# Spreading the paged-decode beats over the units of prompt attention by their key blocks

**Trace summary.** How to read it: one execution, slowest core, us unless ns; L and a number is a source line. 1 busy time by engine, 2 the same in 40 slices (tenths; PEclk the granted TensorE clock), 3 DMA queues, 4 the chain that set the end, 5 groups by cost and what they waited for, 6 DMA issues and landing times.

```text
span 1414.4 us, 24197 instructions
## 1 busy us (share of the span) xinstructions
PE 1252.0 (89%) x9261; PEld 891.3 (63%) x9261; DVE 625.7 (44%) x1464; ACT 367.6 (26%) x756; POOL 123.0 (9%) x288
## 2 busy tenths in 40 slices
PE   6999997999999899987777878999896499999986
PEld 5666875667678788664455545455453387887852
DVE  4001316435364646465867766375525312121117
ACT  4021201211222224234554554222122011111113
POOL 4400000000000002020000000100000111111022
PEclk9999998999999999999898999999998599999998
DMA  8811001010020106669898899999970699999837
GB/s 256 287 52 31 30 30 45 31 43 19 3 90 2 61 0 225 202 240 321 283 314 280 287 303 334 345 324 334 306 251 19 198 312 301 296 300 298 277 127 293
DMA packets 158308, 274.03 MB, mean 194 GB/s; under 512 B 13448, under 2 KB 72752, under 8 KB 158208
## 3 DMA queue, kind: packets, MB, share of 16 engines
q1 hardware_dynamic: 139776, 217.46, 46.0%
q0 software_dynamic: 11648, 38.39, 7.7%
q10 hardware_dynamic: 6784, 16.85, 3.3%
HBM read 235.55 MB, written 37.09 MB: 193 GB/s over the span
## 4 chain that ended last, share of the span: by engine, by line
PE 71%; DVE 13%; SPq 5%; issue 4%; DMA 3%; ACT 3%; another core or an unknown queue 0%; POOL 0%; DVEq 0%; ACTq 0%; POOLq 0%
PE bank L1085 16%; PE bank L1088 13%; PE bank L1509 10%; PE bank L1368 5%; PE bank L1529 4%; DVE arena L1787 4%; PE bank L1134 4%; SPq L557 3%; PE bank L1213 3%; PE bank L1254 3%; DMA arena<-in_cache_k_dram 2%; PE bank L1320 1%; PE bank L1062 1%; PE bank L1298 1%; PE bank L1524 1%
## 5 line engine op out<-in xcount | busy, mean ns | idle before, releaser
L1085 PE MATMUL bank<-arena 128*128 128x352 f32 x768 | 239.3, 470 | 0.0
L1085 PEld LDWEIGHTS bank<-arena 128*128 128x128 f32 x768 | 147.4, 195 | 80.8 <-issue 6.6
L1088 PE MATMUL bank<-arena 128*128 128x256 f32 (+1 forms) x864 | 195.5, 384 | 0.6 <-issue 0.6
L1088 PEld LDWEIGHTS bank<-arena 128*128 128x128 f32 (+1 forms) x864 | 155.2, 183 | 33.1 <-issue 5.5
L1787 DVE STREAM_TRANSPOSE arena<-arena 128x512 f32<-128x512 f32 x256 | 156.1, 676 | 22.5 <-DMA arena<-in_cache_k_dram 22.2
L1509 PEld LDWEIGHTS bank<-arena 128*128 128x128 f32 x1024 | 143.2, 193 | 9.2 <-issue 9.2
L1509 PE MATMUL bank<-arena 128*128 128x160 f32 x1024 | 144.3, 302 | 1.9 <-DVE arena L2099 1.9
L1368 PE MATMUL bank<-arena 128*128 128x512 f32 x256 | 118.3, 605 | 0.9 <-ACT arena L910 0.9
L1213 PE MATMUL bank<-arena,tab 128*32 128x256 f32 x1024 | 69.2, 416 | 33.9 <-DVE arena L1787 24.9
L766 ACT ACTIVATE arena<-bank 128x352 f32<-128x352 f32 x48 | 22.3, 464 | 234.2 <-PE bank L1085 234.2
L1368 PEld LDWEIGHTS bank<-arena 128*128 128x128 f32 x256 | 46.5, 192 | 53.3 <-issue 53.1
(11 more groups left out here) (342 smaller groups left out, 1485.0 us busy)
## 6 DMA issues: line engine op xcount, KB each, us to landing
arena<-in_cache_k_dram SPq DMA_DIRECT2D x256, 256.0 KB, 5.0
arena<-in_cache_v_dram SPq DMA_DIRECT2D x256, 256.0 KB, 4.0
arena<-in_expert_w_dram SPq DMA_DIRECT2D x48, 1024.0 KB, 8.3
arena<-in_w_in_dram SPq DMA_DIRECT2D x14, 1024.0 KB, 5.1
expert_scratch<-route POOLq DMA_DIRECT2D x40, 256.0 KB
expert_scratch<-arena ACTq DMA_DIRECT2D x16, 512.0 KB
out_dram<-arena SPq DMA_DIRECT2D x12, 512.0 KB, 3.0
arena<-in_x_prompt_dram SPq DMA_DIRECT2D x4, 1024.0 KB, 9.1
```

What stands on the lines that cost most here:

```text
L1085: mm = nc.tensor.matmul(bank(g)[:, 0:N3], w[:, k, c * P:(c + 1) * P], hT[:, k * TOK + n * N3:k * TOK + (n + 1) * N3], start=(k == 0), stop ...
L1088: mm = nc.tensor.matmul(bank(g)[0:ROWS[c], 0:256], tok(hT, k, c), w[:, k, :], start=(k == 0), stop=(k == KC - 1))
```

**Old kernel.**

| what | value |
|---|---|
| time, median of 3 runs | 1416.24 us (1415.13 to 1417.66) |
| the profiled execution's own time | 1416.24 us |
| its span in the trace | 1414.4 us |
| PE (TensorE) busy | 1252.0 us (89%) |
| DVE (VectorE) busy | 625.7 us (44%) |
| ACT (ScalarE) busy | 367.6 us (26%) |
| moved from and to HBM | 193 GB/s over the span |

**Reference program.**

```python
def diff_attend(q, segments, q_pos, rel_bias, lam):
    for k, _, k_pos in segments:
        s = jnp.einsum('bqhmd,bkhmd->bmhqk', q, k) * scale          # two maps m
        n = q_pos[:, None] - k_pos[None, :]
        logits.append(jnp.where(n >= 0, s + bias(n), -jnp.inf))
    p = jax.nn.softmax(jnp.concatenate(logits, axis=-1), axis=-1)
    attn = p[:, 0] - lam * p[:, 1]
    return sum over segments of einsum('bhqk,bkhv->bqhv', attn part, v)

def attend_prompt(q, k, v, lam, l):        # 1024 queries, causal, in blocks of 128
    return diff_attn_prompt(q, k, v, rel_bias, lam)

def attend_sample(q, k, v, lam, l):        # 8 x 4 queries over gathered pages
    kp = cache_k[l][page_table]; vp = cache_v[l][page_table]
    return diff_attend(q, [(kp, vp, past_pos), (k, v, new_pos)], new_pos, rel_bias, lam)

x = x + concatenate([rmsnorm(o_da), o_hg]) @ w_out
x = x + hier_moe(rmsnorm(x), ...)
```

**Change tried.** The table of beats for the units is worked out in another way. Before, unit i of a head gets a weight of (4.5 - i) x 0.44 + 60/32, at least 0.25, halved between the two parts of a large unit, so that the eight units of a head take about 3, 3, 2, 2, 2, 1, 1, 1 beats. After, each part gets beats in proportion to its key blocks: about 0, 1, 1 or 2, 2, 2, 3, 3, 3. The number of beats in the stage, the order of the beats and all other tables stay.

```diff
         units = [(h, i) for h in range(H) for i in range(8)]
         v_beat = [0, 0, 0, 0, 0, 0, 0, 0, 2, 4, 5, 7, 9, 10, 12, 14, 16, 18]
         parts = [(n, part) for n, (h, i) in enumerate(units) for part in range(2 if i >= 4 else 1)]
-        def share(i):
-            return (4.5 - i) * 0.44 + 60 / len(units)
-
-        pages_of = [max(share(units[n][1]), 0.25) / (2 if units[n][1] >= 4 else 1) for n, part in parts]
-        u_beat = [v_beat[-1] + round(60 * sum(pages_of[:k + 1]) / sum(pages_of)) for k in range(len(parts))]
+        blocks = [sum(units[n][1] + 1 if units[n][1] < 4 else 4 if part == 0 else units[n][1] - 3 for n, part in parts[:k + 1]) for k in range(len(parts))]
+        u_beat = [v_beat[-1] + round(60 * n / blocks[-1]) for n in blocks]
         quarters = [(i, q) for i in range(8) for q in range(4)]
```

**Estimate beforehand.** The prediction took no engine as full, the pace being set by whichever engine comes last in each unit. Its terms, -11 us of gain and +15 us of loss, summed to +4 us, so 1420 us, range 1402 to 1437.

**Effect.** Change in run time: +0.9%.

With the beats laid out by key blocks the kernel takes 1428.99 us (median of 7 runs, 1422.70 to 1433.84) against 1416.24 us before (7 runs, 1410.01 to 1419.66). The ratio is 1.009, with a 95% interval of 1.0068 to 1.011: slower by 12.8 us. The profiled execution took 1427.55 us, its span in the trace is 1425.6 us.

A forecast was written before the change was run, and what follows sets the result against it.

The forecast's parts named there:

- The gain from flips no longer waited for: In small units crowded with K beats, spreading beats out wins back 60% of TensorE's 19.1 us behind page flips: -11 us.
- The loss in uncovered small units: Two small units in each of four heads, without beats, each wait about 1.9 us for the exponentials: +15 us.
- The late pages: The last three beats, all in the last unit, free ring slots late; the next stage's start hides it; no size given.
- The strongest way to the other side: In the units' stage, even DMA wins back half of 25 us idle, chains stay hidden: about 1404 us; chance of faster 0.36.

**Why the prediction was right in direction and too small.**

The prediction said 1420 us (1402 to 1437) with slower as the likeliest outcome, at a chance of 0.49; measured were 1428.99 us, 12.8 us slower than 1416.24. The direction and the range held. The size did not: +4 us were forecast, and what made the kernel slower was a cost for which the sum had no term. So the direction was in part luck.

**The main cause.** The change moved TensorE's work out of units where TensorE had some room into units that could not take so much more of it. 24 of 60 decode beats went from the small units (query blocks 0 to 3 of a head) to the large ones, by the two tables of beats, and 18 of them were value beats, which ask nothing of VectorE's page flips. The small units took 119.8 us in sum before and 99.7 after, the large ones 111.9 and 142.7: a beat gave back 0.84 us and cost 1.28. Its price on TensorE is some 1.06 us (69.2 us of matmuls over 64 key beats, 66.3 us over 64 value beats). In the large units TensorE's busy time rose by 31.1 us (93.1 to 124.2), and their length by 30.8. Cutting the beats' matmuls to a quarter in both placements, with page traffic already cut to a quarter in both, brought the gap from 7.6 to 2.4 us (1367.59 against 1365.20 us), a step that the spread of the runs leaves uncertain by several us. It shortened the changed placement's large units from 132.9 to 122.1 us and left those of before as they were (109.7 and 110.1 us): for 20 beats the large units had room, for 44 they had not.

**What holds the small units.** It is not TensorE. In four versions of the changed placement (as it is, with 64 more matmuls, with a quarter of the page traffic, with a quarter of the beats' matmuls too) they took 98.8 to 101.4 us, while TensorE's busy time there went from 70.3 to 84.3 us. In the kernel before TensorE had less room there: the 64 matmuls of 128x128 cost it 5.8 us, and a quarter of the beats' matmuls won 5.1 us. VectorE flips key pages for 36.5 us there before and for 36.4 us after, so this load stayed while TensorE's left, and VectorE is busy 79.2 of 99.7 us after, 87.4 of 119.8 before. That points to VectorE and to the units' own chain; neither was tried alone. TensorE's matmuls seem to fill 75.6 of the 99.7 us after, but much of that was at the lower clock; its weight loads take 37.9 us, 38%, against 88.5 of 142.7 us, 62%, in the large units. The Trainium skill, in "Perfetto Trace Analysis", Identifying the Most-Contended Engine, tells the reader to judge TensorE by its matmul FLOPs against the peak and the share of its weight loads, and not by matmul busy time; these traces agree as to the weight loads, 76% busy there and yet room.

**The gain from flips no longer waited for (-11 us).** The prediction gave TensorE back 60% of the 19.1 us that it stood behind page flips. The wait did shrink: of these 19.1 us 15.9 lay in the units before, and in the stage after none of TensorE's listed waits is for flips. But 11.4 us of waits for ScalarE, which takes the key scores, stand in its place (4.4 before), and TensorE ran at half clock for more of the time: the stage's clock went from 0.94 to 0.88, its busy time from 181.8 to 199.8 us for the same number of matmuls. A wait that goes away is not time won when the engine then works slower.

**The loss in uncovered small units (+15 us).** This step failed. It put the loss where beats were taken away: the small units would stand for a chain that nothing covers. Such waits did come up. TensorE stood 16.1 us in the small units for their own steps on VectorE and ScalarE, against 1.1 us before. VectorE's waits for exponentials, from which the prediction took the size, hardly moved, 34.8 to 36.8 us. But the small units got shorter by 20.1 us all the same: the 15.9 us of waits for page flips went from them, and 25.0 us of TensorE's work on beats (47.1 to 22.1). The loss came up in the large units, at +30.8 us: the sum had no term for what a beat costs there, as if it filled gaps wherever it stands.

**The late pages.** The prediction said that the last three beats, all in the last unit, would free their ring slots late, and that the next stage would hide it. It did not quite: the output projection behind the units, from its first matmul to its last, took 210.6 us before and 214.0 after, with 9.0 and 12.2 us of TensorE's waits for page flips, and 202.8 us in both with a quarter of the page traffic. To the end of the program these 3.4 us were made up for in this pair of traces (550.7 and 550.8 us). The last unit also had to wait for its own pages, 2.15 and 1.60 us on TensorE, after the DMA engines had stood with a share of 0.01 in 6 us at the start of the last head's large units, where their queue waited 8.0 us for ring slots. With a quarter of the page traffic in both kernels the gap was 7.6 us instead of 12.8, and the last head's large units took 32.1 us instead of 40.9. So late pages are worth about 5 of the 12.8 us, uncertain by a few us.

**The strongest way to the other side.** It was that beats in proportion to a unit's work keep the DMA engines even. They got less even: their share in the stage fell from 0.89 to 0.80, and in the small units from 0.89 to 0.97 down to 0.67 to 0.85. Small units hold few beats but still last some 25 us a head, so the ring fills and transfers stop: the DMA queue waited 54.8 us for ring slots in the stage, 44.6 us before.

**The clock explains little of it.** In the small units it fell with the beats, from 0.88 to 0.95 down to 0.73 to 0.86. The Trainium skill, in "TensorE: Matmul & The Clock Gate", Part 1, says that the clock is granted by how busy TensorE has lately been; the traces agree. Extra matmuls that raised it to 0.86 to 0.93 left the small units at 101.4 us (99.7 without them) and the kernel at 1429.2 us (1429.0). That is the matmuls' cost less what the clock gave back; but over the four versions named above their mean clock (weighted by length) lay between 0.71 and 0.88, while their lengths differed by 2.6 us at most. In the large units the clocks do not differ enough: with a quarter of the page traffic their mean was 0.96 in both placements, and the lengths 132.9 and 109.7 us.

**What stays open.** With page traffic and beat matmuls both at a quarter, 2.4 us by the medians and 2.9 us in the stage are left, no more than the medians' intervals. In that pair the changed placement's large units still took 122.1 us against 110.1, and its small ones 100.8 against 109.9, so much of what a beat costs and gives back is not its matmuls. The beats' other steps, softmax steps and evictions on VectorE and ScalarE, may be its price; that was not tried alone. What would bind the small units with fewer flips was not tried either.

**What to carry to other kernels.**

Filler work belongs where the engine that it uses has room and something else sets the pace; the size of the host's own work is a poor guide, since it can mean that this same engine will be full. Ask of each piece of filler which engine it loads: here a key beat loads VectorE (2.7 us of page flips) and TensorE (1.08 us), a value beat TensorE alone (1.04 us), and three quarters of what moved was the second kind. And before taking filler out of a stretch, ask how short the stretch can get without it: 60% less of it (16 beats for 40) shortened the small units by 17%.

**What the runs showed of the hardware that was not expected.**

A lower granted clock need not show in the length of a stretch: over four versions of the changed placement the small units' mean clock lay between 0.71 and 0.88, and their length between 98.8 and 101.4 us. Busy time and waits can both mislead at a low clock: the same 2315 matmuls took 181.8 us at a mean clock of 0.94 and 199.8 us at 0.88, while TensorE's idle time in the stage fell from 50 to 43 us (231.8 - 181.8, 242.4 - 199.8) and the stage got 10.6 us longer.
